# Two merge additions moved from VectorE to GpSimd, and the low parts of weight slabs made one step earlier at the end of each mixer

**Profiler page.** How to read it: one execution, slowest core, us unless ns; L and a number is a source line. 1 busy time by engine, 2 the same in 40 slices (tenths; PEclk the granted TensorE clock), 3 DMA queues, 4 the chain that set the end, 5 groups by cost and what they waited for, 6 DMA issues and landing times.

```text
span 3464.9 us, 59508 instructions
## 1 busy us (share of the span) xinstructions
PE 3385.0 (98%) x23844; PEld 3124.4 (90%) x23844; DVE 2600.9 (75%) x2921; ACT 1640.7 (47%) x1741; POOL 179.1 (5%) x144
## 2 busy tenths in 40 slices
PE   8999999999899999999999999999999999999999
PEld 7998898998699998699999889999999999999998
DVE  7778678776677777577877867777788777777876
ACT  4464344444544445444546434544545454454544
POOL 0000003000000000000000000000160000015000
PEclk9999999999999999899999999999999999999999
DMA  6553284554155554155555325455544545553454
GB/s 244 191 186 122 86 248 176 194 182 162 73 196 190 195 182 158 49 182 183 193 187 189 121 87 205 171 195 193 182 147 159 206 170 197 191 183 136 169 196 168
DMA packets 98937, 592.88 MB, mean 171 GB/s; under 512 B 25684, under 2 KB 26836, under 8 KB 27736
## 3 DMA queue, kind: packets, MB, share of 16 engines
q1 hardware_dynamic: 97280, 586.34, 47.2%
q10 hardware_dynamic: 1496, 4.20, 0.3%
HBM read 588.40 MB, written 2.11 MB: 170 GB/s over the span
## 4 chain that ended last, share of the span: by engine, by line
PE 86%; DVE 8%; issue 3%; ACT 2%; DMA 1%; SPq 0%; DVEq 0%; ACTq 0%
PE wide L557 25%; PE wide L558 13%; PE wide L426 8%; PE wide L427 7%; PE wide L428 7%; PE acc L427 7%; PE acc L428 7%; PE acc L426 7%; DVE low L1593 2%; DVE work L1875 1%; ACT high L1136 1%; PE acc L1003 1%; PE acc L796 1%; PE acc L628 1%; PE wide L639 0%
## 5 line engine op out<-in xcount | busy, mean ns | idle before, releaser
L1593 DVE TENSOR_TENSOR low<-raw,high 128x2048 fp32r<-128x2048 f32 x531 | 1223.5, 2307 | 243.0 <-ACT high L1136 240.7
L557 PE MATMUL wide<-xs,high 128*128 128x512 f32 x3840 | 1337.8, 390 | 4.9 <-DVE low L1593 4.9
L1136 ACT ACTIVATE high<-raw 128x2048 fp32r<-128x2048 f32 x550 | 1048.5, 1909 | 582.9 <-PE acc L428 359.1
L558 PE MATMUL wide<-xs,low 128*128 128x256 f32 x3840 | 1082.8, 282 | 0.0
L557 PEld LDWEIGHTS wide<-xs,high 128*128 128x128 f32 x3840 | 720.8, 188 | 153.5 <-issue 4.2
L558 PEld LDWEIGHTS wide<-xs,low 128*128 128x128 f32 x3840 | 725.7, 189 | 0.0
L426 PE MATMUL acc<-ends,high 128*128 128x256 f32 x2112 | 588.9, 279 | 1.0 <-DVE low L1593 1.0
L427 PE MATMUL acc<-ends,high 128*128 128x256 f32 x2112 | 588.8, 279 | 0.0
L428 PE MATMUL acc<-ends,low 128*128 128x256 f32 x2112 | 588.8, 279 | 0.0
L426 PE MATMUL wide<-xs,high 128*128 128x256 f32 x1912 | 547.5, 286 | 11.4 <-DVE low L1608 11.4
L427 PE MATMUL wide<-xs,high 128*128 128x256 f32 x1912 | 538.2, 281 | 0.0
(11 more groups left out here) (229 smaller groups left out, 3576.6 us busy)
## 6 DMA issues: line engine op xcount, KB each, us to landing
raw<-stream SPq DMA_DIRECT2D x550, 1024.0 KB, 4.8
work<-rpb SPq DMA_DIRECT2D x16, 256.0 KB, 6.6
work<-bias_shifted ACTq DMA_DIRECT2D x2, 1024.0 KB, 4.8
cst<-consts SPq DMA_DIRECT2D x1, 1050.0 KB, 11.4
x<-x_in SPq DMA_DIRECT2D x1, 1024.0 KB, 4.9
raw<-stream SPq DMA_DIRECT2D x2, 512.0 KB, 7.2
work<-bias_by_distance ACTq DMA_DIRECT2D x2, 512.0 KB, 4.6
bias_shifted<-work ACTq DMA_DIRECT2D x1, 1024.0 KB, 3.9
```

The costliest lines, as they stand in the source:

```text
L557: nc.tensor.matmul(out[:, n, :, :], wh, xs[:, :, k, :], start=(k == 0), stop=False, skip_group_check=True)
L558: last = nc.tensor.matmul(out[:, n, 0, :], wl, xh[:, k, :], start=False, stop=(k == KC - 1), skip_group_check=True)
L1136: nc.scalar.activation(high[:, s % HIGH, :], raw[:, s % RAW, :], ACT.Copy).then_inc(high_ready, 1)
L1593: v.tensor_tensor(low[:, s % LOW, :], raw[:, s % RAW, :], high[:, s % HIGH, :].bitcast(F32), ALU.subtract).then_inc(low_ready, 1)
```

**Starting point.**

| | before |
|---|---|
| median of 3 runs | 3459.79 us |
| profiled execution | 3466.67 us |
| span of its trace | 3464.9 us |
| TensorE matmul busy | 3385.0 us (98%) |
| TensorE weight load busy | 3124.4 us (90%) |
| VectorE busy | 2600.9 us (75%) |
| ScalarE busy | 1640.7 us (47%) |
| GpSimd busy | 179.1 us (5%) |
| mean granted TensorE clock | 0.984 |

**Task.**

```python
x = x + 0.5 * swiglu(rmsnorm(x, ffn1_norm), ...)
h = rmsnorm(x, mix_norm)
z = h @ w_in
...                                   # four branches: p_conf, p_sc, p_swa, p_fox
g = sigmoid(z_gate).reshape(bsz, t, 4, 1024)
merged = (g[:, :, 0] * p_conf + g[:, :, 1] * p_sc
          + g[:, :, 2] * p_swa + g[:, :, 3] * p_fox)
x = x + merged @ w_out                # the out projection
x = x + 0.5 * swiglu(rmsnorm(x, ffn2_norm), ...)
```

**Modification.** It has three parts. (1) In the branch mixers the two additions that bring the second and third branch into `br_m` (128x2048 each) leave VectorE and are made by GpSimd, behind its share of the convolution; a new semaphore `added` orders them ahead of the last merge. (2) In `residual`, `lows` is called in the first three of the four steps with the slab of its own step, in place of the second and third with the slab of the step before. Slab s2 + 1 of the feed-forward behind a mixer thus has its low part by the end of `residual`, and with `low_early=True` `token_norm` no longer makes it there in two halves, and TensorE waits for it whole. (3) In the branch mixers ScalarE's split `ahead(s + 15)` is made ahead of the sigmoids of gates 2 and 3 and no longer behind them.

```diff
--- before.py
+++ after.py
@@ -234,6 +234,7 @@
         mix_taken = sem("mix_taken")
         mix_ready = sem("mix_ready")
         merged = sem("merged")
+        added = sem("added")
         pool_step = sem("pool_step")
         conv_ready = sem("conv_ready")
         s_done = sem("s_done")
@@ -1100,7 +1101,7 @@
                 ffn(s1, False)
                 {"hg": hg, "na": na, "mla": mla, "branches": branches}[kind](sm)
                 ot_base += {"hg": 0, "na": 8, "mla": 8, "branches": 4}[kind]
-                ffn(s2, False)
+                ffn(s2, True)
 
 
 
@@ -1485,9 +1486,9 @@
                 turned(2)
                 output_high(1)
                 exponents(3)
+                ahead(s + 15)
                 gate(2)
                 gate(3)
-                ahead(s + 15)
                 c.up(evac, 4)
                 ahead(s + 16)
                 turned(3)
@@ -1698,8 +1699,8 @@
                     if j:
                         low_part(2 * j - 2, gain)
                         low_part(2 * j - 1, gain)
-                        if j < 3:
-                            lows(s + j - 1)
+                    if j < 3:
+                        lows(s + j)
                 low_part(KC - 2, gain)
                 low_part(KC - 1, gain)
 
@@ -2263,6 +2264,7 @@
                         pair = br_m[:, 2 * j:2 * j + 2, :]
                         own(v.tensor_tensor(pair if first else g, b[:, :, :], g, ALU.mult), evac)
                         if last:
+                            dve.wait_ge(added, 2 * l + 2)
                             own(v.tensor_tensor(pair, pair, g, ALU.add), merged)
                             if j:
                                 merged_low(j - 1)
@@ -2318,7 +2320,6 @@
                 lows(s + 26)
                 gate(s + 27, 12)
                 lows(s + 27)
-                link(v.tensor_tensor(br_m, br_m, act3(5), ALU.add))
                 q = variance(T, 2 * P)
                 c.up(sq_ready)
                 gate(s + 28, 13)
@@ -2333,7 +2334,6 @@
                 link(v.tensor_tensor(br_conv, br_conv, sg[:, :, :], ALU.mult))
                 split(br_conv, 6, 2, mix_ready, (oh, ol))
                 lows(s + 29)
-                link(v.tensor_tensor(br_m, br_m, act3(6), ALU.add))
                 gate(s + 30, 15)
                 c.up(sig_ready)
                 branch(s + 31, 0, 17, last=True)
@@ -2389,7 +2389,7 @@
                     mla(sm, gain)
                 else:
                     branches(sm, layer - LAYERS_1, gain)
-                ffn(s2, f"norm{layer + 1}_0" if layer + 1 < len(MIXERS) else None, False)
+                ffn(s2, f"norm{layer + 1}_0" if layer + 1 < len(MIXERS) else None, True)
 
 
 
@@ -2425,6 +2425,11 @@
                         pool.wait_ge(pool_step, steps)
                     else:
                         ins.then_inc(conv_ready, 1)
+                for br in (1, 2):
+                    pool.wait_ge(low_ready, s + 24 + br + LOW + 1)
+                    if br == 2:
+                        pool.wait_ge(added, 2 * l + 1)
+                    nc.gpsimd.tensor_tensor(br_m, br_m, act3(4 + br), ALU.add).then_inc(added, 1)
 
 
 
```

**Forecast.** TensorE, busy 98% of the span, was taken as the bound, so only its waits count. Merge -4.4, split +4.4 and residual +4.5 made about +4 us on 3459.8: 3464 us, range 3454 to 3473.

**After the run.** Change in run time: +0.66%.

The changed kernel took 3484.72 us (median of 4 runs, 3483.49 to 3489.0) against 3459.18 us before (4 runs): a ratio of 1.0066, with a 95% interval of 1.0053 to 1.008. By the medians it is slower by 25.5 us, and the ratio, which is taken over more executions, is 23 us; I had forecast 4 us and a range that ended at 3473 us.

The account below looks back on a forecast made before the run.

Parts of the forecast that it names:

- where TensorE waits in the out projection, and how long: Out projection behind the six mixers: steps of about 6.2 us against 5.6 us; waits 0.3 us in four, 1.5 to 2 us in two.
- where TensorE waits at the first merged branch: Branch mixers, first evacuation of the branch: last sigmoid at 3159.6 and not 3156.67, costing about 2.2 us each.
- what a wait costs: Whole kernel: TensorE waits added or removed were summed directly as time, -4.4 + 4.4 + 4.5, about +4 us.
- 4.4 us (the split): Both branch mixers: the earlier weight split delays the last sigmoid and costs about 2.2 us each, 4.4 us.
- 4.5 us (the residual): Out projections: each step's rest waits for ScalarE's split, costing 4 to 5 us, entered in the sum as 4.5.
- the merge gives 2.2 us in each branch mixer: End of each branch mixer: without VectorE's two additions the last merge moves about 2.2 us forward, gaining 4.4 us.
- Sign: Whole kernel: about 4 us slower; chances 0.06 faster by over 0.3%, 0.80 within 0.3%, 0.14 slower.

**Why the prediction was wrong.**

**The outcome.** The change made the kernel 23 to 25 us slower (ratio 1.0066), where about 4 us were forecast. Two of its three parts make all of it: with the residual part alone the kernel took 14 us more (ratio 1.0043), with the earlier split alone 12 us more (1.0040), and with the merge on GpSimd alone no difference could be told (0.9996, 0.9987 to 1.0005). As means, 13.9 + 11.8 - 1.6 = 24.1 us.

**Main cause.** Each of the two parts makes work that TensorE soon needs wait for a weight split on ScalarE, and TensorE waits in turn: 2.1 us behind each branch mixer and 0.37 us behind each of the other four (the residual part), and 2.46 us at the first merged branch of each branch mixer (the split). These are 5.7 us and 4.9 us. Behind each of the long ones TensorE's granted clock falls to the lower level: the next 100 matmul starts take 1.6 to 1.7 us more than in the kernel before, at all eight places in the traces. With that a wait of 2.1 us costs 3.9 us at its own place and one of 2.46 us costs 4.3 us, in all 9.3 us for the residual part and 8.5 us for the split. The rest, up to the measured 13.9 and 11.8 us, isn't placed: the mean clock of all executions fell from 0.9866 to 0.9842 and 0.9844, worth 8.2 us and 7.5 us, of which 3.3 us each lie behind the waits, and with five executions each both times are uncertain by about 5 us. Two kernels that keep these parts and change only the order on ScalarE show that each part's whole cost comes by these waits. With the split made ahead of the step's other ScalarE work, the residual part cost nothing (ratio 0.9995, and TensorE's waits of 2.1 us gone); with the split put between the two sigmoids, TensorE waited 0.51 us and not 2.46 us, and the kernel was as fast as before (0.9999).

**Step: where TensorE waits in the out projection, and how long.** Said: steps of 6.2 us in place of 5.6 us, hence 0.3 us in four mixers and 1.5 to 2 us in two. Measured: 6.26 us, 0.37 us and 2.1 us. Right in mechanism and place; the waits were a little longer.

**Step: where TensorE waits at the first merged branch.** Said: the last sigmoid about 3 us later and 2.2 us of wait in each mixer. Measured 2.46 us, in four of four. Right, and a little longer.

**Step: what a wait costs. This failed.** The sum took a microsecond of wait for a microsecond of time. The profile of before held the warning: its granted clock was 0.984 and not 1, so a part of the span ran at half speed, and I read nothing of where and after what. The two terms of 4.4 us (the split) and 4.5 us (the residual) measured 11.8 and 13.9 us. Busy time doesn't show it: in the 11 us behind the residual's wait in layer 5, TensorE is busy all the time, at a granted clock of 0.84 and with 77 matmuls, where it made 88 at 1.00 before. The Trainium skill ("TensorE: Matmul & The Clock Gate", section "What's actually happening") puts it that "the default state is throttled, and activity releases the throttle". These traces agree in so far as the level fell behind each of the eight new waits and rose again while TensorE worked; but in the kernel before it was also the lower one from 3144 to 3151 us, where TensorE counts as busy throughout.

**Step: the merge gives 2.2 us in each branch mixer. This failed as well,** for two reasons. First, GpSimd's addition takes 4.6 us in which VectorE's subtraction of two SBUF operands stands still: it took 6.19 us in place of 2.29 us, twice in each mixer, so VectorE was relieved of 4.6 us and lost 7.8 us, and TensorE waited 3.3 us at the end of each mixer in place of 2.2 and 2.9 us. I had asked only whether GpSimd would be in time for the last merge, though the trace of before showed the two engines in each other's way: GpSimd's step that starts at 3148.06 us takes 3.00 us beside VectorE's subtraction, and the same step about 0.93 us otherwise. Second, even with the additions left out altogether, the kernel was no faster (1.0004, 0.9994 to 1.0015): the merge then waited 1.82 us for a sigmoid that stands behind a split on ScalarE, and TensorE's wait fell to 1.5 us per mixer and not to zero.

**Sign.** The kernel was slower, as the middle of the forecast had it, but a loss of over 0.3% had a chance of only 0.14. The spread of the executions doesn't excuse the miss: 21 of the unchanged kernel lie between 3456 and 3471 us, but the two medians of it, over 21 and 23 executions, are 1.5 us apart.

**What stays open.** With the merge on GpSimd alone TensorE waited 4.0 us more and had a better clock (0.98845), and the time stayed the same. Why the clock was better there is not known. It isn't the end of the two mixers, where the one wait of 2.0 us has become shorter ones: the 100 matmul starts behind that wait took 13.88 and 13.48 us in the kernel before and 13.49 and 13.48 us here, which is 0.4 us in all. And with the additions left out, where that wait is gone as well and no lower clock follows, the mean clock was 0.98618. Open too is where the rest of the two parts' cost lies.

**What to carry to other kernels.**

Where TensorE is busy nearly all the time, look up the granted clock behind each wait before pricing a new one: here new waits of 2.1 to 2.5 us cost 1.7 to 1.9 times their length at their own place, and the kernel lost more than twice their length over its whole span. An engine works through its queue in order, so a prefetch step (here the split of a later weight slab) that is put ahead of a ready short step makes that step wait for the prefetch's input too; put it behind what is ready and ahead of what is not. And when work moves to GpSimd, ask what VectorE runs meanwhile, not only whether GpSimd is in time.

**What the hardware showed that I had not expected.**

- Behind each of four waits of 2.1 us (two branch mixers, in two kernels' traces) and each of four of 2.46 us TensorE ran at the lower level for 3.2 to 3.4 us, though these waits were short and lay in stretches of full work. Length alone doesn't decide it: behind the wait of 2.0 us that the kernel before already had at the end of each branch mixer the next 100 starts took at most 0.8 us longer in any trace, and behind one of 2.3 us near 553 us of the span the clock stayed whole in seven of eight traces. Behind the 0.51 us waits at the split's place the level didn't fall.
- GpSimd's 128x2048 float32 addition takes 4.60 us, twice VectorE's 2.29 us. Its 128x256 additions in the kernel before have a mean of 1.07 us, but that mixes two kinds: the median is 0.74 us, and those that run beside a VectorE subtraction take up to 2.72 us. So the hold goes both ways. VectorE and then GpSimd, in the kernel before:

```profile
3147.99 2.28 DVE L1593 TENSOR_TENSOR low<-raw,high 128x2048 fp32r<-128x2048 f32 x1
3148.06 3.00 POOL L2418 TENSOR_SCALAR work<-work,prm 128x256 f32<-128x256 f32 x1
3151.14 0.74 POOL L2421 TENSOR_TENSOR work<-work 128x256 f32<-128x256 f32 x1
```

- GpSimd's addition held up VectorE's subtraction for all of what was left of it, and VectorE's evacuation from PSUM (0.68 us), most of which ran beside GpSimd's second addition, had its usual length.
